# Gates and output projections of two attentions computed by feature instead of by token, and values copied tile by tile

### What is the reference?

```python
(dq, dk, dv, dgate, cq, ckv, kr, mgate, g_diff, g_mla) = jnp.split(h @ w_in[layer], split_idx, axis=-1)
...
kv = (ckv @ w_ukv[layer]).reshape(b, s, MLA_HEADS, MLA_NOPE + MLA_V).transpose(0, 2, 1, 3)
k_nope, mv = kv[..., :MLA_NOPE], kv[..., MLA_NOPE:]
...
o_mla = causal_multimap_attention(mq, mk, mv, jnp.ones((1,), jnp.float32), (MLA_NOPE + MLA_ROPE) ** -0.5)
...
merged = (jax.nn.sigmoid(g_diff) * (o_diff @ w_proj_diff[layer])
          + jax.nn.sigmoid(g_mla) * (o_mla @ w_proj_mla[layer]))
x = x + merged @ w_out[layer]
```

### What does the change do?

The gates' inputs and the output projections are computed by feature: 128 columns of weights stand, 512 tokens move, and block x of a half c holds features 128 (x mod 4) on of that half, tokens 512 (x div 4) on. The sum comes out with features on the partitions and is split directly from SBUF; its transposes are gone. A projection block waits for the attention outputs of four tiles of tokens instead of one, and a tile of the last projection waits for the sum's blocks that hold its tokens. Apart from that, the second attention's values are copied from PSUM by ScalarE as each tile is ready, no longer after the last of the eight.

```diff
             W.pump(key, times=units if last else 1)
+
+        def pe_block_steps(pe, key, x, us, last, emptied):
+
+            b = bank[key] = allb.next()
+            wait_all(pe, free[b])
+            cols, tok = block_of(x)
+            for j, (u, wh, wl) in enumerate(us):
+                pe.wait_ge(*w_lo[u])
+                for k in range(2):
+                    e = j == 3 and k == 1
+                    pe.mm(Bk[b], wh[:, k, cols], AH[:, 2 * j + k, tok], j + k == 0, False)
+                    pe.mm(Bk[b], wh[:, k, cols], AL[:, 2 * j + k, tok], False, False)
+                    m = pe.mm(Bk[b], wl[:, k, cols], AH[:, 2 * j + k, tok], False, e)
+                    if e:
+                        m.then_inc(*mm_done(*key))
+                    elif last and k == 1:
+                        m.then_inc(*w_used(u))
+                if last:
+                    W.done(u, (mm_done, key) if j == 3 else (w_used, u))
+                if j == 3:
+                    free[b] = [emptied]
+                yield
+
+        def block_of(x):
+
+            return slice(128 * (x % 4), 128 * (x % 4) + 128), slice(512 * (x // 4), 512 * (x // 4) + 512)
...
         gated_m = AF[:, 8192:12288].rearrange("p (t d) -> p t d", t=8)
-        MG = R[:, 8192:16384].rearrange("p (t d) -> p t d", t=8)
+
+        MG = R[:, 8192:16384].rearrange("p (c s) -> p c s", c=8)
         X1 = R[:, 0:8192].rearrange("p (t d) -> p t d", t=8)
...
         back_at = {key: back_ring[n % 4] for n, key in enumerate(back)}
+
+        def sum_at(buf, c, x):
+
+            return buf[:, 4 * c + x % 4, block_of(x)[1]]
...
                         key = ("g", 0, kind, t)
-                        yield from pe_tokens_steps(pe, key, 512, t, us, [], t == 7, out_act[key])
+                        yield from pe_block_steps(pe, key, t, us, t == 7, out_act[key])
...
                     key = ("g", 1, kind, t)
-                    pe_tokens(pe, key, 512, t, us, [], t == 7, out_act[key], units=2 if kind else 4)
+                    for _ in pe_block_steps(pe, key, t, us, t == 7, out_act[key]):
+                        pass
+                    W.pump(key, times=(2 if kind else 4) if t == 7 else 1)
                     if kind == 0 and t < 2:
...
                         b = bank[("proj", *key)] = allb.next()
-                        wait_all(pe, free[b] + [t_lo["o", 1, t, 0] if kind else t_lo["o0", t]])
-                        tok = slice(128 * t, 128 * t + 128)
+                        cols, tok = block_of(t)
+                        wait_all(pe, free[b] + [t_lo["o", 1, t // 4 * 4 + 3, 0] if kind else t_lo["o0", t // 4 * 4 + 3]])
                         for j, (u, wh, wl) in enumerate(us):
                             pe.wait_ge(*w_lo[u])
                             for k in range(2):
-                                pe.mm(Bk[b], OH[kind][:, 2 * j + k, tok], wh[:, k, :], j + k == 0, False)
-                                pe.mm(Bk[b], OH[kind][:, 2 * j + k, tok], wl[:, k, :], False, False)
-                                m = pe.mm(Bk[b], OL[kind][:, 2 * j + k, tok], wh[:, k, :], False, j + k == 2)
+                                pe.mm(Bk[b], wh[:, k, cols], OH[kind][:, 2 * j + k, tok], j + k == 0, False)
+                                pe.mm(Bk[b], wh[:, k, cols], OL[kind][:, 2 * j + k, tok], False, False)
+                                m = pe.mm(Bk[b], wl[:, k, cols], OH[kind][:, 2 * j + k, tok], False, j + k == 2)
                             if j:
...
                             turn_gate(1, n - 8)
-                        elif kind and n >= 2:
-                            parts(("m", (n - 2) // 8, (n - 2) % 8), MG[:, (n - 2) % 8, 512 * ((n - 2) // 8):512 * ((n - 2) // 8) + 512], 4,
-                                  [merged[(n - 2) // 8, (n - 2) % 8]])
             W.may_grow = True
             W.extra_raw = {2: [(pv_done, ("mla", 15))]}
-            for t in (6, 7):
-                parts(("m", 1, t), MG[:, t, 512:1024], 4, [merged[1, t]])
-            wait_all(pe, [t_lo["m", 1, 7, 0]])
             allb.ids, allb.i = list(range(6)), -1
...
                 for t in range(8):
-                    pe_tokens(pe, ("out", c, t), 512, t, us, [], t == 7, out_dve["out", c, t], units=2 if c else 4)
+                    pe_tokens(pe, ("out", c, t), 512, t, us, [t_lo["m", 1, t // 4 * 4 + 3]], t == 7, out_dve["out", c, t], units=2 if c else 4)
                     if c == 1:
...
                     turn_mq(7)
-            act.wait_ge(*mm_done["mv", 7])
-            for t in range(8):
+            for t in range(8):
+                act.wait_ge(*mm_done["mv", t])
                 act.act(mV3[:, t, :], Bk[at("mv", t)], ACT.Copy).then_inc(*out_act("mv", t))
...
             def before_mla(s):
-                for t in {16: range(3), 17: range(3, 8)}.get(s, ()):
+                for t in {16: range(4), 17: range(4, 8)}.get(s, ()):
                     split_o0(t)
+
+            def first_part_m(c, x):
+
+                wait_all(act, [merged[c, x], mm_done["proj", 1, 1, x // 4 * 4 + 3] if c else mm_done["proj", 1, 0, 7]])
+                act.act(sum_at(AH, c, x), sum_at(MG, c, x), ACT.Copy).then_inc(*t_hi("m", c, x))
...
                         elif kind and n >= 3:
-                            act_parts(act, ("m", (n - 3) // 8, (n - 3) % 8), 4, (n - 3) % 8, lo=4 * ((n - 3) // 8))
-            for t in (5, 6, 7):
-                act_parts(act, ("m", 1, t), 4, t, lo=4)
+                            first_part_m((n - 3) // 8, (n - 3) % 8)
+            for x in (5, 6, 7):
+                first_part_m(1, x)
             fa = 0
...
-            final_banks = [t_lo["m", 1, 7, 0]]
+            final_banks = [weighted[1, 1, 7]]
             for c in range(2):
...
             def beside_mla(s):
-                for t in {16: range(3), 17: range(3, 8)}.get(s, ()):
+                for t in {16: range(4), 17: range(4, 8)}.get(s, ()):
                     tok = slice(128 * t, 128 * t + 128)
...
             def parts_m(n):
-                dve_parts(dve, ("m", n // 8, n % 8), 4, n % 8, lo=4 * (n // 8))
+                c, x = n // 8, n % 8
+                dve.wait_ge(*t_hi["m", c, x])
+                dve.tt(sum_at(AL, c, x), sum_at(MG, c, x), sum_at(AH, c, x).bitcast(F32), ALU.subtract).then_inc(*t_lo("m", c, x))
...
                         w = back_at[kind, c, t]
-                        dve.tt(w if kind else MG[:, t, 512 * c:512 * c + 512], Bk[at("proj", *key)], w, ALU.mult).then_inc(*weighted(*key))
+                        dve.tt(w if kind else sum_at(MG, c, t), Bk[at("proj", *key)], w, ALU.mult).then_inc(*weighted(*key))
                         n = 8 * c + t
...
                     wait_all(po, [weighted[c, 1, t], weighted[c, 0, t]])
-                    m = MG[:, t, 512 * c:512 * c + 512]
+                    m = sum_at(MG, c, t)
                     po.tt(m, m, back_at[1, c, t], ALU.add).then_inc(*merged(c, t))
...
             get("norm_final", MASK, bass_rows(a["norm_final"].rearrange("(a n) -> a n", a=1), 128))
-            wait_all(sp, [tr_done["m", 1, 7, 0]])
+            wait_all(sp, [t_lo["m", 1, 7]])
             get("norm_mix_pre", g2row, row("norm_mix_pre_2"))
             W.load_until(sp, ("out", 1, 7))
```

### What does the profiler show before the change?

How to read it: one execution, slowest core, us unless ns; L and a number is a source line. 1 busy time by engine, 2 the same in 40 slices (tenths; PEclk the granted TensorE clock), 3 DMA queues, 4 the chain that set the end, 5 groups by cost and what they waited for, 6 DMA issues and landing times.

```text
span 2442.0 us, 42112 instructions
## 1 busy us (share of the span) xinstructions
PE 2350.7 (96%) x18276; PEld 1915.8 (78%) x18276; DVE 1036.6 (42%) x1830; ACT 806.5 (33%) x1508; POOL 287.9 (12%) x313
## 2 busy tenths in 40 slices
PE   7999999999899999999999989989999999999998
PEld 5776778998767878886687878878788888888886
DVE  6324553121244425304545535665644343443434
ACT  4223542232433314314444334434521212212122
POOL 1200002120101110000000002221310101101013
PEclk9999999999999999999999989999999999999999
DMA  4110102022201443300121220004321111111103
GB/s 159 35 52 27 57 33 94 22 87 76 74 1 63 132 151 101 99 18 28 31 70 35 65 72 17 13 20 155 121 61 43 44 52 52 52 44 45 51 26 138
DMA packets 113787, 153.56 MB, mean 63 GB/s; under 512 B 14049, under 2 KB 74721, under 8 KB 113282
## 3 DMA queue, kind: packets, MB, share of 16 engines
q1 hardware_dynamic: 105826, 122.55, 16.1%
q0 software_dynamic: 7776, 28.32, 3.0%
HBM read 122.01 MB, written 28.84 MB: 62 GB/s over the span
## 4 chain that ended last, share of the span: by engine, by line
PE 87%; DVE 6%; ACT 3%; issue 2%; DMA 1%; POOL 0%; DVEq 0%; SPq 0%; ACTq 0%; POOLq 0%
PE PS L101 82%; PE PS L104 5%; DVE R L71 2%; DVE W L63 1%; DVE Wr L63 1%; DVE Ar L63 1%; ACT Wr L97 1%; ACT C L97 0%; DVE A L63 0%; ACT PS L98 0%; DVE R L63 0%; ACT A L97 0%; ACT R L97 0%; DVE C L85 0%; DMA RAWS<-w_in 0%
## 5 line engine op out<-in xcount | busy, mean ns | idle before, releaser
L101 PE MATMUL PS<-Wr,Ar 128*128 128x512 f32 (+2 forms) x3168 | 739.7, 390 | 6.9 <-ACT R L97 3.0
L101 PEld LDWEIGHTS PS<-Wr,Ar 128*128 128x128 f32 x3168 | 582.5, 190 | 129.4 <-ACT C L97 9.5
L101 PE MATMUL PS<-Ar,Wr 128*128 128x512 f32 (+1 forms) x2592 | 602.3, 393 | 1.7 <-DVE Ar L63 1.6
L101 PEld LDWEIGHTS PS<-Ar,Wr 128*128 128x128 f32 (+1 forms) x2592 | 487.9, 189 | 106.4 <-DVE Ar L63 2.2
L101 PE MATMUL PS<-Wr,Rr 128*128 128x512 f32 (+1 forms) x1848 | 419.2, 386 | 0.0
L101 PEld LDWEIGHTS PS<-Wr,Rr 128*128 128x128 f32 x1848 | 341.4, 188 | 68.7
L63 DVE TENSOR_TENSOR Wr<-RAWS,Wr 128x1024 fp32r<-128x1024 f32 (+2 forms) x155 | 186.5, 1210 | 391.8 <-ACT Wr L97 390.7
L97 ACT ACTIVATE Wr<-RAWS 128x1024 fp32r<-128x1024 f32 (+2 forms) x155 | 160.0, 1039 | 406.2 <-PE PS L101 362.1
L63 DVE TENSOR_TENSOR R<-PS,R 128x512 f32<-128x512 f32 x240 | 160.8, 689 | 133.0 <-PE PS L101 133.0
L97 ACT ACTIVATE R<-PS 128x512 f32<-128x512 f32 (+3 forms) x120 | 65.3, 554 | 367.9 <-PE PS L101 230.2
L101 PE MATMUL PS<-A 64*64 64x64 f32 (+2 forms) x4096 | 144.9, 232 | 13.3 <-ACT A L97 6.5
(11 more groups left out here) (143 smaller groups left out, 1971.6 us busy)
## 6 DMA issues: line engine op xcount, KB each, us to landing
RAWS<-w_in SPq DMA_DIRECT2D x35, 512.0 KB, 4.2
RAWS<-w_ffn_up SPq DMA_DIRECT2D x32, 512.0 KB, 4.1
RAWS<-w_ffn_down SPq DMA_DIRECT2D x32, 512.0 KB, 3.5
RAWS<-w_in_first SPq DMA_DIRECT2D x25, 512.0 KB, 3.8
weights_kept<-C POOLq DMA_DIRECT2D x32, 256.0 KB, 2.3
C<-weights_kept SPq DMA_DIRECT2D x32, 256.0 KB, 2.6
RAWS<-w_out SPq DMA_DIRECT2D x16, 512.0 KB, 3.9
x_kept<-R POOLq DMA_DIRECT2D x16, 512.0 KB, 3.0
```

The lines of the kernel that those rows point to most:

```text
L101: return self.e.matmul(out, l, r, start=start, stop=stop) if self.e else self.none
```

### How fast was the old version?

| what | value |
|---|---|
| time, median of 3 runs | 2442.06 us (2438.28 to 2449.43) |
| the profiled execution's own time | 2443.81 us |
| its span in the trace | 2442.0 us |
| TensorE matmul busy | 2350.7 us (96%) |
| VectorE busy | 1036.6 us (42%) |
| ScalarE busy | 806.5 us (33%) |
| GpSimd busy | 287.9 us (12%) |
| share of TensorE in the chain that ended last | 87% |
| mean granted TensorE clock | 0.983 of full speed |

### Did it help?

New time over old: 0.9924, so faster.

The kernel after takes 2425.49 us (median of 5 runs, 2421.54 to 2427.97) where the kernel before takes 2443.41 us (median of 5, 2438.28 to 2449.43): a ratio of 0.9924 with a 95% interval of 0.9903 to 0.9945. That is 17.9 us less. The profiled execution took 2422.60 us, with a span of 2420.8 us.

What follows compares the result with a forecast made beforehand. TensorE was taken to bound the kernel where the change acts; terms of -3.5, -6.4, -5.25 and -1.6 us sum to 16.8 us, so 2442.06 - 16.8 = 2425 us, 8 times in 10 between 2414 and 2435.

Steps and rivals of the forecast that it cites:

- The swap of standing and moving sides costs nothing: Gates and projections: 24 and 12 matmuls per block stay; 0.227 us each with mostly tokens moving, 0.228 us with weights moving.
- fear of 0.26 us per matmul: Gates' 768 and projections' 384 matmuls at 0.26 instead of 0.228 us: +37 us, 2462 us; slower by over 0.5%: 0.06.
- From 645 us on the chain of waits runs along TensorE's matmuls, but for two places: Chain from 645 us follows TensorE's matmuls except the handover to the second attention and the sum's way into the last projection.
- the four terms: On the path: values' copies -3.5 us, projection transposes -6.4 us, pause before last projection -5.25 us, slower matmuls after it -1.6 us.
- Seven copies of the values leave the path, -3.5 us: Before the second attention: eight copies, 4.03 us, stood between TensorE and it; tile by tile about one, 0.5 us, remains.
- 14 groups of transposes at 0.46 us, -6.4 us: Second projection: a tile takes 3.19 us with transposes, 2.73 us without; 14 tiles lose 0.46 us each.
- a pause of 5.25 us before the last projection: Between matmuls ending at 876.50 us and output projection at 881.75 us; goes because first four tiles need only earlier blocks.
- The first matmuls after the pause run slower, -1.6 us: Last projection's first 12 matmuls take 4.61 us instead of 3.00 us after the pause; -1.6 us if it goes.
- Later stages might give back some microseconds: After the changed part: a later stage that waits for data could give back some microseconds of the gain.

### Why was the prediction right?

The prediction was 2425 us, between 2414 and 2435; measured were 2425.49 us. The main cause of the gain is that TensorE, which sets the pace there, no longer turns the sum between the blocks of the second projection and no longer waits for the whole of it before the last projection: 11.58 us of transposes and waiting went there, of 17.58 us that the change gives in the traces. Put back one by one into the kernel after, the wait for the whole sum cost 7.05 us in the trace (7.0 us by the medians), 1.58 us of it behind the pause, and the transposes 7.4 us (7.5 us); put back together they left the kernel at 2440.24 us, no different from the kernel before with only the values' copies changed, 2440.93 us.

- *The swap of standing and moving sides costs nothing.* Right. With the wait and the transposes put back, the stretch of the output projections took 102.48 us against 102.52 us in the old layout. The 192 matmuls of the second projection with tokens moving take 43.80 us, 0.228 us each, the pace at which weights moved before. The later half of the gates took 92.09 us in both kernels. The prediction's fear of 0.26 us per matmul did not come true.
- *From 645 us on the chain of waits runs along TensorE's matmuls, but for two places.* Right where the four terms lie. Further on it was read too widely: from 924.56 to 983.77 us the chain of the kernel before goes mostly over VectorE and ScalarE. It cost the forecast nothing: the stage after the last projection's 288 matmuls takes TensorE 42.46 us before and 42.57 us after.
- *Seven copies of the values leave the path, -3.5 us.* Right: the wait before the attention fell from 4.12 us to 0.69 us, 3.43 us.
- *14 groups of transposes at 0.46 us, -6.4 us, and a pause of 5.25 us before the last projection.* Right as a sum, 11.65 us forecast and 11.58 us measured, but the split between the two has errors that nearly cancel. In the kernel before only 13 groups stand between projection blocks, 13 x 0.46 = 6.0 us; the last three stand behind the last block, in the pause. So the fourteenth was counted twice, 0.46 us too much. The pause was taken from the modelled end of the last block's matmuls; by the pace of a block they end at 873.50 + 2.73 = 876.23 us, and the pause to 881.75 us is 5.5 us, 0.27 us more than forecast. Put back alone, all 16 groups cost 7.32 us and the wait 5.47 us (the stretch up to the last projection, against the kernel after); put back together they cost 11.54 us and not 12.79 us, since three groups then run while TensorE has to wait anyway.
- *The first matmuls after the pause run slower, -1.6 us.* Right, 1.75 us. In the kernel before, the 288 matmuls of the last projection, to the next transposes, took 67.04 us after pauses of 2.34 and 1.41 us, at a mean granted clock of 0.97; in the kernel after 65.29 us at 1.00. With only the wait put back it was 66.87 us at 0.98; with only the transposes put back, which keep TensorE at work, 65.39 us at 1.00. So it is the pause that costs the clock, not the transposes. Of the two levels, 2.4 GHz is what the kernel after has there throughout, and the lower means are stretches with a part at 1.2 GHz. The Trainium skill, "TensorE: Matmul & The Clock Gate", section "What's actually happening", says that "the default state is throttled, and activity releases the throttle"; these traces agree, with 1.5 to 1.75 us lost where TensorE had sat idle for 3.75 to 5.3 us in all.
- *A term that was left out.* The same happens at the attention's start. After the 4.12 us of waiting its first four matmuls took 1.22 us, after 0.69 us they took 0.71 us, and the first twenty 5.76 us and 3.19 us; the granted clock of the first 10 us or so was 0.73 and 1.00. Of these 2.57 us only 0.82 us reached the end of the stretch, as VectorE and ScalarE set the pace of the first attention steps: with the faster matmuls TensorE waits for them for 2.68 us there, before for 1.26 us.
- *The forecast of 2425 us itself.* That it came out within half a microsecond is luck. The sum forecast was 16.8 us, with the term left out 17.6 us, and the medians differ by 17.9 us (13.4 to 23.7); the kernel before, from which the sum was taken at 2442.06 us, had a median of 2443.41 us with two more runs and of 2445.45 us over 30 others.
- *Later stages might give back some microseconds.* None is seen: from the next stage's transposes to the end, the two spans have 1493.21 and 1493.30 us. As this stretch differs by up to 5.4 us among six kernels that have the same work there, a few microseconds either way would not show.

The profiled pair differs by 21.2 us, more than the medians. Ahead of the values' copies 3.71 us are gone, 3.23 us of them in the first 50 us, which the change does not touch; what made that start faster is not settled beyond its granted clock, 1.00 instead of 0.94.

Whether the old layout with the finer wait alone would have lost its pause too was not tried. There the last transposes stand in TensorE's own queue and wait for the sum, 2.34 us in the kernel before.

### What carries over to other kernels?

Where one engine has no gaps, price a change by what leaves or enters that engine's own queue: here each 128 x 128 transpose cost its 0.114 us in full, although its mean duration in the profile is 278 ns, and a change of layout that kept the queue's contents was worth nothing. Choose the layout in which a result comes out as its reader needs it, and let the reader wait for the blocks that it reads and not for the last one: the first four tiles of the last projection, which read earlier blocks only, hid a chain over three other engines that cost 5.3 us of waiting when every tile waited for the last block. A pause is dearer than it is long, since the first matmuls behind it run at the lower clock; count that in, about a third more here (1.58 us behind a pause that cost 5.47 us).

### What did the hardware show unasked?

GpSimd's additions of two products became slower though they are the same work, 128 x 512 float32 from SBUF to SBUF. This group of the kernel before, in its second projection, and then of the kernel after (x count | busy, mean ns):

```profile
L63 POOL TENSOR_TENSOR R<-R,C 128x512 f32<-128x512 f32 x16 | 20.6, 1290 | 65.3 <-DVE C L63 65.3
```

```profile
L63 POOL TENSOR_TENSOR R<-R,C 128x512 f32<-128x512 f32 x16 | 25.6, 1604 | 54.7 <-DVE C L63 54.7
```

What runs beside them in the timeline of the kernel after is VectorE's split, which now reads both inputs from SBUF (`Ar<-R,Ar`); before it read one from PSUM (`Ar<-PS,Ar`). First two lines of the kernel before, then three of the kernel after:

```profile
858.05 0.68 DVE L63 TENSOR_TENSOR Ar<-PS,Ar 128x512 fp32r<-128x512 f32 x1
858.22 1.29 POOL L63 TENSOR_TENSOR R<-R,C 128x512 f32<-128x512 f32 x1 [1.11 <-DVE C L63]
...
827.89 1.29 POOL L63 TENSOR_TENSOR R<-R,C 128x512 f32<-128x512 f32 x1 [1.43 <-DVE C L63]
...
857.65 0.68 DVE L63 TENSOR_TENSOR Ar<-R,Ar 128x512 fp32r<-128x512 f32 x1
857.81 1.66 POOL L63 TENSOR_TENSOR R<-R,C 128x512 f32<-128x512 f32 x1 [1.06 <-DVE C L63]
```

The kernel with the copies alone has 1291 ns, all three others with the new layout 1600 to 1603 ns, so it goes with the layout. Within the kernel after it goes with the split: the first three additions, the last of them at 827.89 us, have no such split beside them and take 1.29 us, and the thirteen that have one take 1.66 us or more. A kernel in which nothing changes but where the split reads from was not run. The Trainium skill, "SBUF — State Buffer", section "Who interferes with whom", states that a VectorE instruction with two inputs in SBUF contends with a GpSimd instruction that reads SBUF; the 0.37 us agree with it. It costs nothing in the kernel after, where TensorE waits for none of these additions. With the wait for the whole sum put back, the last addition (1.64 us) stands in the pause.
